# Two-pass value products with both halves in one stationary operand, in a hybrid attention layer

## What was changed

v_hi takes 64 columns and v_lo the other 64 of one stationary operand `v_pair`. Two products per block of keys (by probs_hi, by probs_lo) then give, for both heads' columns, the v_hi part in output rows 0 to 63 and the v_lo part in rows 64 to 127. ScalarE copies the part that stands in the other half of the rows into `across`, VectorE adds the parts and multiplies the sum by the gate. For the last unit of a pass the copy, the sum and the gate stand behind `rope_q` and `split_q` of the next pass's first tile.

```diff
-        v_hi_a, v_lo_a = (at(n, branch_at + where, [P, 4, A_KV, P], F32R)
-                          for n, where in (("v_hi_a", 8192), ("v_lo_a", 12288)))
+        v_pair = at("v_pair", branch_at + 8192, [P, 4, A_KV, P], F32R)
+        across = at("across", branch_at + 12288, [P, 2, P])
...
+            def move_halves(u, a):
+
+                act.wait_ge(out_psum, a + 1)
+                if u > 1:
+                    act.wait_ge(gated_a, a - 1)
+                for hh in range(2):
+                    main, rest = (slice(A_DH * n, A_DH * n + A_DH) for n in (hh, 1 - hh))
+                    last = nc.scalar.activation(across[main, u % 2, :], ps_out[rest, hh * P:hh * P + P], ACT.Copy)
+                last.then_inc(halves_moved, 1)
...
+                    if stage == "values" and kind == "a" and u < A_UNITS - 1:
+                        move_halves(u, first_unit + u)
...
+                    if with_attention and ("values", A_UNITS - 1) in A_PLAN.get(g, ()):
+                        move_halves(A_UNITS - 1, unit_a(i - 1) + (A_UNITS - 1))
...
             def gate_out(kind, u, a, i):
 
-                dve.wait_ge(out_psum, a + 1)
+                dve.wait_ge(halves_moved, a + 1)
                 j, b = divmod(u, 4)
                 for hh in range(2):
-                    g = gate_a[half[hh], j, b * P:(b + 1) * P]
-                    last = nc.vector.tensor_tensor(g, ps_out[half[hh], hh * P:hh * P + P], g, ALU.mult)
+                    whole = across[half[hh], u % 2, :]
+                    last = nc.vector.tensor_tensor(whole, ps_out[half[hh], hh * P:hh * P + P], whole, ALU.add)
                 last.then_inc(out_gated, 1)
+                dve.wait_ge(out_gated, a + 1)
+                g = gate_a[:, j, b * P:(b + 1) * P]
+                nc.vector.tensor_tensor(g, across[:, u % 2, :], g, ALU.mult).then_inc(gated_a, 1)
                 if b == 3 and j == 1:
-                    dve.wait_ge(out_gated, a + 1)
+                    dve.wait_ge(gated_a, a + 1)
                     split_gated(kind, gate_a[:, j, :], i + A_ITERS * j, i * 2 + j)
...
-                    elif stage == "values" and kind == "a":
+                    elif stage == "values" and kind == "a" and u < A_UNITS - 1:
                         gate_out(kind, u, a, i)
...
                         sinks_out(0, i, unit_a(i))
                         split_q(0, i * 2)
+                    if with_attention and ("values", A_UNITS - 1) in A_PLAN.get(g, ()):
+                        gate_out("a", A_UNITS - 1, unit_a(i - 1) + (A_UNITS - 1), i - 1)
...
-                            for n, (v, p) in enumerate(((v_hi_a, probsT_hi), (v_lo_a, probsT_hi), (v_hi_a, probsT_lo))):
-                                if n == 2:
+                            for p in (probsT_hi, probsT_lo):
+                                if p is probsT_lo:
                                     pe.wait_ge(probsT_rest, a + 1)
                                 for kb in kbs:
-                                    last = nc.tensor.matmul(ps_out[:, 0:2 * P], v[:, b - 1 + kb, j, :],
+                                    last = nc.tensor.matmul(ps_out[:, 0:2 * P], v_pair[:, b - 1 + kb, j, :],
```

More of the change, by code:

```diff
@@ L338, in build @@
         out_psum, out_gated = sem("out_psum"), sem("out_gated")
+        halves_moved, gated_a = sem("halves_moved"), sem("gated_a")
         collected, weighed, near_spread, mixed = sem("collected"), sem("weighed"), sem("near_spread"), sem("mixed")
@@ L367, in by_residue, with v_part @@
             return t.rearrange("p (r b j) -> p r b j", b=4, r=NR)
-        def twice(t):
-            return t.rearrange("p b v (c d) -> p (b v) c d", c=2)
+        def v_part(c):
+            return v_pair.rearrange("p b v (c d) -> p (b v) c d", c=2)[:, :, c, :]
         def turned_v():
-            return ps_turn.rearrange("p (n d) -> p n d", d=A_DH).unsqueeze(2).to_broadcast([P, 8, 2, A_DH])
+            return ps_turn.rearrange("p (n d) -> p n d", d=A_DH)
         def slot_o(q):
@@ L777, in iter_a @@
                         act.wait_ge(v_turned, 1)
-                        nc.scalar.activation(twice(v_hi_a), turned_v(), ACT.Copy).then_inc(v_hi_ready, 1)
+                        nc.scalar.activation(v_part(0), turned_v(), ACT.Copy).then_inc(v_hi_ready, 1)
+                    if with_attention and ("values", A_UNITS - 1) in A_PLAN.get(g, ()):
+                        move_halves(A_UNITS - 1, unit_a(i - 1) + (A_UNITS - 1))
                     if last and bank < 2:
@@ L803, in iter_b @@
                         attend("b", B_PLAN, g, unit_b(h - 1), h - 1)
+                    if first and ("values", A_UNITS - 1) in A_PLAN.get(g, ()):
+                        move_halves(A_UNITS - 1, unit_a(A_ITERS - 1) + (A_UNITS - 1))
                     if last and group < 2 and bank < 3 and not (first and group == 0 and bank == 0):
@@ L1147, in attend @@
                 if kind == "a" and g == 15:
-                    dve.wait_ge(out_gated, first_unit + A_UNITS // 2)
+                    dve.wait_ge(gated_a, first_unit + A_UNITS // 2)
                     split_gated(kind, gate_a[:, 0, :], i, i * 2)
@@ L1156, in _ @@
             dve.wait_ge(v_hi_ready, 1)
-            nc.vector.tensor_tensor(twice(v_lo_a), turned_v(), twice(v_hi_a).bitcast(F32), ALU.subtract).then_inc(v_a_ready, 1)
+            nc.vector.tensor_tensor(v_part(1), turned_v(), v_part(0).bitcast(F32), ALU.subtract).then_inc(v_a_ready, 1)
             rope(k_rot[:], shifted[:], ps_scores[:, 0:SEQ], kv_full, k_read, 1, 0, "a", cos_a, sin_a)
@@ L1225, in iter_b @@
                         rope_b_sine(h, first, done_group, tile)
+                    if first and ("values", A_UNITS - 1) in A_PLAN.get(g, ()):
+                        gate_out("a", A_UNITS - 1, unit_a(A_ITERS - 1) + (A_UNITS - 1), A_ITERS - 1)
                     if last and group == 1 and bank == 3:
@@ L1590, in attend @@
                             kbs = (1,) if b == 0 else (0, 1)
-                            for n, (v, p) in enumerate(((v_hi_a, probsT_hi), (v_lo_a, probsT_hi), (v_hi_a, probsT_lo))):
-                                if n == 2:
+                            for p in (probsT_hi, probsT_lo):
+                                if p is probsT_lo:
                                     pe.wait_ge(probsT_rest, a + 1)
                                 for kb in kbs:
-                                    last = nc.tensor.matmul(ps_out[:, 0:2 * P], v[:, b - 1 + kb, j, :],
+                                    last = nc.tensor.matmul(ps_out[:, 0:2 * P], v_pair[:, b - 1 + kb, j, :],
                                                             p[:, 2 * kb:2 * kb + 2, :].rearrange("p c q -> p (c q)"),
-                                                            start=kb == kbs[0] and n == 0, stop=kb == 1 and n == 2)
+                                                            start=p is probsT_hi and kb == kbs[0], stop=p is probsT_lo and kb == 1)
                         else:
```

## What the kernel has to compute

```python
o = jnp.einsum('nchgqk,nckhd->ncqhgd', p, vv.astype(jnp.float32))
o = o / denom_t[..., None]
...
y_a = jnp.einsum('bse,ed->bsd', (o_a * jax.nn.silu(gate_a.astype(jnp.float32))).astype(x.dtype), w_pa)
```

## Where the time went without the edit

| | |
|---|---|
| time, median of 3 | 1379.71 us (1379.18 to 1380.14) |
| profiled execution, its own time | 1380.62 us |
| its span in the profile | 1378.8 us |
| TensorE matmul busy (share of span) | 1359.5 us (99%) |
| VectorE busy | 479.4 us (35%) |
| ScalarE busy | 574.7 us (42%) |
| GpSimd busy | 671.2 us (49%) |
| TensorE busy from 84 to 142 us | 57.78 of 58.00 us |
| TensorE busy from 255 to 312 us | 55.97 of 57.00 us |

### One profiled run, no edit

The page is one execution under the profiler, slowest core; times in us unless marked ns, Lnnn a source line. Parts: engine busy times, 40 slices in busy tenths (PEclk is TensorE's granted clock), DMA queues, the critical chain, the costliest instruction groups (busy, mean ns, idle before and its releaser), DMA issues.

```text
span 1378.8 us, 19889 instructions
## 1 busy us (share of the span) xinstructions
PE 1359.5 (99%) x6488; PEld 1153.5 (84%) x6488; DVE 479.4 (35%) x846; ACT 574.7 (42%) x971; POOL 671.2 (49%) x512
## 2 busy tenths in 40 slices
PE   9999999999999999999999999999999999999996
PEld 7888888888988988898898888888888888888884
DVE  4866665662030223204111011010101202287688
ACT  5465464543471374356247222222222222445442
POOL 4633443455455556546454555464555636422214
PEclk9999999999999999999999999999999999999998
DMA  8442241445374355337444344653536446377674
GB/s 258 132 127 77 76 137 49 134 115 126 91 167 144 81 115 141 124 86 167 145 111 141 89 151 117 144 139 101 171 94 159 123 127 146 98 246 259 202 253 154
DMA packets 204990, 190.07 MB, mean 138 GB/s; under 512 B 16528, under 2 KB 178576, under 8 KB 204944
## 3 DMA queue, kind: packets, MB, share of 16 engines
q1 hardware_dynamic: 191344, 151.74, 37.8%
q0 software_dynamic: 13600, 37.75, 11.3%
HBM read 185.23 MB, written 41.94 MB: 165 GB/s over the span
## 4 chain that ended last, share of the span: by engine, by line
PE 68%; issue 16%; POOL 11%; DMA 2%; DVE 1%; ACT 1%; POOLq 0%; SPq 0%; ACTq 0%
PE acc L1517 61%; POOL w_lo L577 6%; POOL w_lo L576 5%; PE ps_scores L1517 2%; DMA raw<-w_in 1%; PE ps_out L1517 1%; PE ps_turn L1517 1%; PE ps_out L1607 1%; DMA raw<-w_out 0%; PE ps_turn L1579 0%; DVE z L1375 0%; PE ps_scores L1544 0%; DMA raw<-xT 0%; PE ps_scores L1541 0%; DVE x_lo L983 0%
## 5 line engine op out<-in xcount | busy, mean ns | idle before, releaser
L576 POOL TENSOR_TENSOR w_lo<-raw,w_hi 128x512 fp32r<-128x512 f32 x242 | 322.7, 1334 | 689.9 <-ACT w_hi L630 567.9
L1517 PE MATMUL acc<-x_hi,w_hi 128*128 128x512 f32 x1216 | 477.9, 393 | 0.0
L1517 PE MATMUL acc<-x_hi,w_lo 128*128 128x512 f32 x1216 | 474.2, 390 | 0.0
L1517 PE MATMUL acc<-x_lo,w_hi 128*128 128x512 f32 x1216 | 474.0, 390 | 0.0
L630 ACT ACTIVATE w_hi<-raw 128x1024 fp32r<-128x1024 f32 x224 | 234.2, 1056 | 338.8 <-PE acc L1517 330.0
L577 POOL TENSOR_TENSOR w_lo<-raw,w_hi 128x512 fp32r<-128x512 f32 x242 | 333.7, 1379 | 0.0
L1517 PEld LDWEIGHTS acc<-x_hi,w_lo 128*128 128x128 f32 x1216 | 228.2, 188 | 48.0
L1517 PEld LDWEIGHTS acc<-x_hi,w_hi 128*128 128x128 f32 x1216 | 228.5, 188 | 44.3 <-POOL w_lo L577 0.2
L1517 PEld LDWEIGHTS acc<-x_lo,w_hi 128*128 128x128 f32 x1216 | 228.5, 188 | 44.1
L1240 DVE TENSOR_TENSOR part_a<-acc,part_a 128x512 f32<-128x512 f32 x16 | 11.1, 691 | 321.7 <-PE acc L1517 321.5
L1517 PE MATMUL acc<-w_hi,x_lo 128*128 128x384 f32 x256 | 85.6, 334 | 0.0
(11 more groups left out here) (275 smaller groups left out, 1605.4 us busy)
## 6 DMA issues: line engine op xcount, KB each, us to landing
raw<-w_in SPq DMA_DIRECT2D x384, 128.0 KB, 2.3
q_left<-w_out POOLq DMA_DIRECT2D x12, 2048.0 KB, 13.6
raw<-w_in SPq DMA_DIRECT2D x256, 96.0 KB, 2.6
raw<-q_left SPq DMA_DIRECT2D x32, 512.0 KB, 4.7
raw<-w_in SPq DMA_DIRECT2D x64, 192.0 KB, 3.0
raw<-w_pa SPq DMA_DIRECT2D x64, 128.0 KB, 6.1
raw<-w_out SPq DMA_DIRECT2D x16, 512.0 KB, 4.4
raw<-xT SPq DMA_DIRECT2D x8, 512.0 KB, 5.0
```

The lines of the kernel that those rows point to most:

```text
L576: nc.gpsimd.tensor_tensor(dst[:, left], raw[:, slot, left], hi[:, left].bitcast(F32), ALU.subtract)
L1517: ins = nc.tensor.matmul(into[:, 0:cols], s, m, start=start and k == 0, stop=stop and k == n - 1)
```

## Timing with the edit

About level: a run takes 0.34% more time than it did.

The changed kernel takes 1384.35 us (median of 7 runs, 1383.31 to 1384.78) against 1379.71 us before; the ratio is 1.0034, with a 95% interval of 1.0024 to 1.0044. The profiled execution of the changed kernel took 1384.04 us, its span is 1382.2 us (before: 1378.8). These spans are only 3.4 us apart because the execution profiled before stood 0.89 us for `more_lo` near its end (1357.55), where the changed one did not; up to there TensorE's products come 4.3 us later in the changed kernel.

A forecast was written before the change was run, and what follows sets the result against it. TensorE was taken to set the pace in the four passes of branch A's attention. Saving 6.6 minus about 0.5 us, against 6.0 lost at three boundaries, gave about nothing: 1379.5 us, range 1375.8 to 1382.8.

The forecast's parts named there:

- The saving: Four passes of branch A's attention: 56 multiplications fewer on TensorE, worth 6.6 us, minus about 0.5 in existing waits.
- The boundary: Three pass boundaries: last unit's gate and split behind splitting of q; each gains 0.2 us, loses about 2.2, 6.0 in all.
- busy without a gap: VectorE behind the splitting of q: second rope, gates, masks of units 0 and 1, normalisation all move back about 2.2 us.
- Inside a pass these have more than a microsecond of slack.: Per unit, two ScalarE copies, two VectorE additions and a product have slack: next turned probabilities come only a block later.
- The slower end named ahead: Last pass, branch B's ropes: VectorE waits for copies, one more microsecond per unit; contended boundary operations: 1384 us (slower: 0.22).

## Looking back

### Why the prediction was wrong

The prediction was no change (1379.5 us, 1375.8 to 1382.8); measured was 1384.35 us. The cause of the slowdown is that the copies, additions and products which the change gives ScalarE and VectorE in place of TensorE's products stand on paths that TensorE waits for, in two places, each of which costs more than half of the saving. Three kernels part it. With only the product v_lo x probs_hi left out of the old kernel the time was 1372.54 us (1380.09 beside it): -7.5 us. With two products, but copy, sum and product only for the last unit of a pass, behind the next q, and the old direct gate in the other units, it was 1380.00 us: +7.5 us for the boundary. The full change, with copy, sum and product in all units, took 1384.35 us: +4.35 us for the other seven units of each pass. Each step is counted from the one before, so that they add up is no proof; the traces bear them out one by one. Against the old kernel TensorE gains 5.9 us in the four passes of the first kernel and about 1 us behind them; in the second it then loses 6.9 us at the three boundaries and nothing between them; in the third it then loses 4.2 us inside the passes and beside branch B's ropes and nothing more at the boundaries.

- **The saving: right.** It was said that 56 products at 0.117 us are worth 6.6 us, of which 0.5 would vanish in existing waits. The trace gives 0.24 us for each unit of two blocks and 5.9 us over the four passes, so waits took about what was said. The products alone gave 7.5 us over the whole kernel (by the interval of the ratio, 4.8 to 9.4); the rest came later, since at the start of branch B's attention TensorE had waited 1.38 us for `probs_b`, and in the kernel without the product it waited 0.23.
- **The boundary: the mechanism was right, the size somewhat low.** It was said that gate and split of the last unit behind the splitting of q push the second rope, the gates and the masks back by 2.2 us and cost 6.0 us net over three boundaries. The trace shows 2.35 us inserted (133.04 to 135.39; the further product, put at 0.2 us, took 0.29), and TensorE waiting 0.97 us for bank 1, 0.26 for bank 2 and 0.63 for unit 0's probsT_lo. By the starts of its products that is 7.1 us for the three boundaries, by the runs 7.5. The placement alone, in the old kernel with its shorter gate, cost 5.3 us. Bank 1 was not in the prediction: it had looked for the wait at the end of the chain, at probsT_lo, and the first part of it came one block after the scores, at a product of the projection. One reading was wrong without harm: VectorE was said to be busy without a gap there, but in the old kernel it stood 1.93 and 1.16 us for ScalarE's exponentials (ahead of 139.16 and 141.70). These waits were as long in the changed kernel, so nothing of the delay was made up in them.
- **The step that failed: "Inside a pass these have more than a microsecond of slack."** The operations added to every unit were set at nothing and cost 4.35 us. The slack was claimed for all units and for one consumer, the turned probabilities of the next unit. It is there in the later units of the first three passes, where TensorE shows no new wait. The first units have none: VectorE still splits the second half of q between their stages, and a later sum there delays the mask, the exponential and the normalisation of the unit after next. In the first pass VectorE's product behind unit 0's sum took 0.65 us beside GpSimd's work, and TensorE waited 0.49 us for unit 2's normalised probabilities (93.67). In the last pass VectorE stood 0.71 us for ScalarE's copy ahead of unit 1's sum, and TensorE waited 0.87 us for unit 3's (274.08). Beside branch B's ropes VectorE stood 0.98 us for a copy ahead of a rope, and TensorE waited 0.57 us for a bank (298.24). With the direct gate in units 0 to 6 those three waits are gone.
- **The slower end named ahead** (waits beside branch B's ropes and contended VectorE operations, 1384 us) came close to the time, in part by luck. Both effects are real: the shift between the two traces grows by 1.3 us beside the ropes, and with the copies left out of units 0 to 6 the new product met GpSimd's subtraction and grew from 0.29 to 1.08 us, and the kernel took 1385.60 us. But most of the loss stands elsewhere: 7.1 us at the boundaries and some 2.7 us inside the passes, against the saving.
- **The place of the last unit was not a mistake of the change.** With it back ahead of the rope the kernel took 1390.81 us: the copy ends at 128.2 us in the changed kernel, a microsecond and a half after the swap of halves that the rope waits for (126.7), so there the sum delays q itself, and TensorE waited 3.20 us for q. The gate was free at the old place only as long as it could run during that swap.

The Trainium skill, in "SBUF — State Buffer", section "Who interferes with whom", says that a VectorE instruction with two inputs from SBUF contends with a GpSimd instruction that reads SBUF, and one with at most one such input, outside the two-port modes, does not. This case's traces agree: in the kernel without copies the product of two SBUF tiles took 0.291 to 0.295 us where GpSimd was idle and 0.64 to 1.085 us where it was at work, while the additions with one input from PSUM took 0.274 to 0.295 us throughout.

What stays open is how the 4.35 us of the units divide between VectorE's added operations and its waiting for ScalarE. In the trace of the changed kernel about 1.4 us (0.7, 0.4 and 0.4 in the first three passes) stand behind sums for which VectorE had not waited, and about 2.8 us (1.3 in the last pass, 1.6 beside the ropes) behind sums for which it had. No run shows that the copies are the cause of the second part: the kernel without copies, in which VectorE's work is longer still beside GpSimd, took 5.6 us more than the one with the direct gate.

### What to carry to other kernels

A saving on the engine that sets the pace is worth its full price only if what replaces it has room on the other engines at every place where it stands; here the slack was there in the later units and missing in the first, so it has to be read at the tightest unit and for each consumer behind it, not in a quiet stretch. An operation that costs nothing because it runs while its engine waits for another one loses that as soon as it gets an input that comes later; moved behind the work it had hidden in, it costs its whole length, here at three places. To size a trade, build the halves: the gain without the cost (1372.5 us) and a part of the cost without the gain (1385.1 us) told more than the whole.

### What the runs showed of the hardware that was not expected

- An idle time of 3.20 us on TensorE was followed by products at half pace: 0.43 us apart instead of 0.23, at a granted clock of 0.50, the 1.2 GHz level, until 6.6 us after work had begun again (196.59 to 203.16). It was so at all three boundaries of that kernel, with slow stretches of 3.4 to 6.6 us. The waits of up to 1.19 us in the changed kernel had no such sequel; its granted clock was 1.00 around all three boundaries (130 to 150, 186 to 206 and 245 to 265 us).
- VectorE operations shrink less than their columns: at 8 columns the five operations of the boundary took 1.19 us (0.17 us each), at 128 and 512 columns 2.35 us (0.29 to 0.69 us each).
- Less work on ScalarE made the kernel no faster but let GpSimd start 0.8 us earlier, into VectorE's operations; the new product's median there was 0.83 us, against 0.29 in the changed kernel (where it too took up to 0.77 us beside GpSimd).
